# Gated delta rule, end of the mixer: order of the two output tiles, and two exchanged PSUM banks

## The edit

- VectorE: `output_taken(0)` and `head_outputs(0)` come ahead of `new_values(3)`, `head_sums(0)` ahead of `state_set(2)`; the low parts of the turned tile 0 come ahead of `output_taken(1)`; one weight split, `split_low(n0 + 20)`, moves from behind `state_set(1)` to behind `head_sums(1)`.
- TensorE: the last `chunk_output` comes behind the turning of tile 0.
- ScalarE: the copies of the turned tile 0 come ahead of both squares of tile 1.
- Tile 0's outputs of the two head groups exchange banks 0 and 1, and the wait for the last gate stands at the second group alone.

```diff
+    out_bank = lambda t, hh: 6 + hh if t else 1 - hh
...
             if c == 1:
-                done(gd_z, 3)
                 done(gd_qe, 3)
             for hh in range(2):
+                if c == 1 and hh:
+                    done(gd_z, 3)
                 done(gd_S, 2 * (c - 1) + hh)
                 for h in range(4 * hh, 4 * hh + 4):
-                    nc.tensor.matmul(ps[r, 6 * t + hh, h % 4 * P:(h % 4 + 1) * P], g_er[:, h, s], g_S[:, c % 2, h, :],
+                    nc.tensor.matmul(ps[r, out_bank(t, hh), h % 4 * P:(h % 4 + 1) * P], g_er[:, h, s], g_S[:, c % 2, h, :],
...
         state_reads(3)
-        for hh in range(2):
-            done(gd_vn, 4 + hh)
-            chunk_output(1, hh)
-        out_by_tiles(pe, i, xpass)
+        def last_outputs():
+            for hh in range(2):
+                done(gd_vn, 4 + hh)
+                chunk_output(1, hh)
+
+        out_by_tiles(pe, i, xpass, last_outputs)
...
         turned_over(0)
+        last_outputs()
         for r in range(3):
             rows(0, r)
         turned_over(1)
...
         output_squares(0, 1)
+        turned_scalar(act, xpass, 0)
         output_squares(1, 0)
-        turned_scalar(act, xpass, 0)
         output_squares(1, 1)
...
         state_set(1)
-        split_low(dve, n0 + 20)
         new_values(2)
+        head_sums(0)
         state_set(2)
-        head_sums(0)
-        new_values(3)
         done(gd_zg, 3)
         output_taken(0)
         head_outputs(0)
-        output_taken(1)
+        new_values(3)
         for half in range(2):
             turned_vector(dve, xpass, 0, half)
+        output_taken(1)
         head_sums(1)
+        split_low(dve, n0 + 20)
         head_outputs(1)
```

More of the change, by code:

```diff
@@ L2601, in chunk_output @@
                 for q, r in enumerate(CK):
-                    last = nc.tensor.matmul(ps[r, 6 * t + hh, h % 4 * P:(h % 4 + 1) * P], g_dec[r, t, h, :], g_value[r, t, h, :],
+                    last = nc.tensor.matmul(ps[r, out_bank(t, hh), h % 4 * P:(h % 4 + 1) * P], g_dec[r, t, h, :], g_value[r, t, h, :],
                                             start=(t == 0 and q == 0 and h == 4 * hh), stop=(h == 4 * hh + 3))
@@ L2688, in gdn_tensor, with out_by_tiles @@
         state_reads(3)
-        for hh in range(2):
-            done(gd_vn, 4 + hh)
-            chunk_output(1, hh)
-        out_by_tiles(pe, i, xpass)
-    def out_by_tiles(pe, i, xpass):
+        def last_outputs():
[3 more added lines that the diff above has]
+        out_by_tiles(pe, i, xpass, last_outputs)
+    def out_by_tiles(pe, i, xpass, last_outputs):
         following = prenorm_edge(2 * i + 1, xpass + 1)
@@ L2805, in output_squares @@
             for h in range(4 * hh, 4 * hh + 4):
-                last = nc.scalar.activation(g_junk[:, h, :], ps[:, 6 * t + hh, h % 4 * P:(h % 4 + 1) * P], ACT.Square,
+                last = nc.scalar.activation(g_junk[:, h, :], ps[:, out_bank(t, hh), h % 4 * P:(h % 4 + 1) * P], ACT.Square,
                                             accum_out=head_ss(i, t)[:, h:h + 1])
@@ L3017, in output_taken @@
                 hs = heads_of(hh)
-                taken.append(ch.mark(nc.vector.tensor_tensor(g_prod[t][:, hs, :], four(6 * t + hh), g_z[:, t, hs, :], ALU.mult)))
+                taken.append(ch.mark(nc.vector.tensor_tensor(g_prod[t][:, hs, :], four(out_bank(t, hh)), g_z[:, t, hs, :], ALU.mult)))
         def head_sums(t):
```

## The computation

```python
def step(s_st, xs):                                   # one chunk, all heads
    qi, kcd_i, val_i, attn_i, kst_i, gl_i = xs
    v_new = val_i - jnp.einsum('bhck,bhkv->bhcv', kcd_i, s_st)
    o = jnp.einsum('bhck,bhkv->bhcv', qi, s_st) + jnp.einsum('bhcs,bhsv->bhcv', attn_i, v_new)
    s_st = s_st * jnp.exp(gl_i)[..., None, None] + jnp.einsum('bhck,bhcv->bhkv', kst_i, v_new)
    return s_st, o
...
o = gated_delta_rule(q, k, v, g, beta)
o = rms_norm(o, norm_g) * jax.nn.silu(z.astype(jnp.float32))
return o.reshape(b, t, GDN_HEADS * GDN_DV).astype(h.dtype) @ w_out
```

## Baseline

| what | us |
|---|---|
| time, median of 3 runs (2433.36 to 2436.23) | 2434.01 |
| the profiled execution's own time | 2434.42 |
| its span | 2432.6 |
| TensorE, VectorE, ScalarE busy | 2365.7 (97%), 1481.2 (61%), 1100.9 (45%) |
| TensorE's wait before the turning of tile 0, first and second pass | 1.5 and 1.5 |
| TensorE's wait before the output product, first and second pass | 3.1 and 3.1 |
| one subtraction of new values, half the heads (two per chunk) | 0.68 |
| `output_taken(0)`, both halves; power of GpSimd for a tile's head norms | 1.29; 1.63 |

### Its profile

One profiled execution on the slowest core, in us unless ns is written; L12 is line 12 of the kernel. 1 busy time (PEld: TensorE's weight loads), 2 busy tenths in 40 slices (PEclk: granted clock), 3 DMA queues, 4 the chain that ended last, 5 costly groups with the idle time before them and its releaser, 6 DMA issues. The chain is left out here.

```text
span 2432.6 us, 42980 instructions
## 1 busy us (share of the span) xinstructions
PE 2365.7 (97%) x18882; PEld 2183.0 (90%) x18882; DVE 1481.2 (61%) x2004; ACT 1100.9 (45%) x1395; POOL 151.1 (6%) x177
## 2 busy tenths in 40 slices
PE   8999999999999999999999999999998999998998
PEld 8999889999999799989889999899997998997997
DVE  5457674565466754568565557755676555866654
ACT  4334743334336543365543345433465334664432
POOL 0100000020000000001210000100001000021000
PEclk9999999999999999999999999999999999999999
DMA  7757355566565365453255554555544555433653
GB/s 232 244 180 161 105 175 189 190 203 210 180 165 153 108 202 189 157 164 106 71 191 190 191 167 139 172 185 185 176 144 162 185 186 177 127 106 105 192 185 117
DMA packets 320810, 405.37 MB, mean 167 GB/s; under 512 B 48688, under 2 KB 281232, under 8 KB 320624
## 3 DMA queue, kind: packets, MB, share of 16 engines
q1 hardware_dynamic: 314960, 383.50, 50.0%
q0 software_dynamic: 5664, 19.13, 2.5%
HBM read 401.55 MB, written 1.05 MB: 166 GB/s over the span
## 5 line engine op out<-in xcount | busy, mean ns | idle before, releaser
L397 ACT CAST w_hi<-raw 128x2048 fp32r<-128x2048 f32 (+2 forms) x363 | 685.8, 1890 | 463.9 <-PE ps L412 404.3
L404 DVE TENSOR_TENSOR w_lo<-raw,w_hi 128x2048 fp32r<-128x2048 f32 (+2 forms) x363 | 815.1, 2270 | 128.4 <-ACT w_hi L397 128.2
L410 PE MATMUL ps<-aT_hi,w_hi 128*128 128x256 f32 x2840 | 809.1, 285 | 0.0
L411 PE MATMUL ps<-aT_lo,w_hi 128*128 128x256 f32 x2840 | 803.3, 283 | 0.0
L412 PE MATMUL ps<-aT_hi,w_lo 128*128 128x256 f32 x2840 | 803.3, 283 | 0.0
L410 PEld LDWEIGHTS ps<-aT_hi,w_hi 128*128 128x128 f32 x2840 | 542.1, 191 | 7.1 <-issue 1.9
L411 PEld LDWEIGHTS ps<-aT_lo,w_hi 128*128 128x128 f32 x2840 | 542.3, 191 | 4.2 <-issue 0.5
L412 PEld LDWEIGHTS ps<-aT_hi,w_lo 128*128 128x128 f32 x2840 | 542.1, 191 | 0.5
L410 PE MATMUL ps<-w_hi,h_hi 128*128 128x512 f32 x928 | 364.0, 392 | 6.1 <-DVE h_lo L1793 4.9
L411 PE MATMUL ps<-w_lo,h_hi 128*128 128x512 f32 x928 | 362.9, 391 | 0.0
L412 PE MATMUL ps<-w_hi,h_lo 128*128 128x512 f32 x928 | 361.7, 390 | 0.0
(11 more groups left out here) (372 smaller groups left out, 1897.9 us busy)
## 6 DMA issues: line engine op xcount, KB each, us to landing
raw<-in_mlp_w SPq DMA_DIRECT2D x128, 1024.0 KB, 5.3
raw<-in_ffn_wd SPq DMA_DIRECT2D x44, 1024.0 KB, 5.0
raw<-in_ffn_wg SPq DMA_DIRECT2D x43, 1024.0 KB, 5.3
raw<-in_ffn_wu SPq DMA_DIRECT2D x43, 1024.0 KB, 5.3
raw<-in_gdn_w_in SPq DMA_DIRECT2D x32, 1024.0 KB, 5.7
raw<-in_mlstm_w_in SPq DMA_DIRECT2D x12, 1024.0 KB, 5.4
raw<-in_diff_w_in SPq DMA_DIRECT2D x12, 1024.0 KB, 5.1
raw<-in_w_in SPq DMA_DIRECT2D x8, 1024.0 KB, 5.2
```

The source lines that it names most:

```text
L397: nc.scalar.copy(used_part(hi_slot(n), n), used_part(raw[:, n % RAW, :], n)).then_inc(hi_ready, 1)
L404: nc.vector.tensor_tensor(used_part(lo_slot(n), n), used_part(raw[:, n % RAW, :], n), used_part(hi_slot(n), n).bitcast(F32), ALU.subtract) ...
L410: nc.tensor.matmul(dst, l_hi, r_hi, start=start, stop=False)
L411: nc.tensor.matmul(dst, l_hi, r_lo, start=False, stop=False)
```

## Timing with the edit

Change in run time: -0.48%.

The changed kernel takes 2423.49 us, median of 7 runs (2420.36 to 2428.1), beside 2433.43 us for the kernel before (7 runs, 2430.57 to 2436.23). The ratio is 0.9952, with a 95% interval of 0.9943 to 0.9962: by the ratio 11.7 us less, between 9.2 and 13.9 us. The difference of the medians is 9.94 us; the interval covers both figures. The span of the profiled execution fell from 2432.6 to 2423.8 us.

A forecast was written before the change was run, and what follows sets the result against it. TensorE, busy 97%, was taken to be bound where it waits, by a chain through VectorE ending the twice-run delta rule. Gains of 8.4 us (4.2 a pass) and 1.2 us of clock, less 0.6 us, gave 2425.0 us, range 2421.0 to 2429.0.

The forecast's parts named there:

- The state set to the product: End of each delta-rule pass: output product begins about 5.4 us after the last state set, not 8.8; 3.4 us a pass.
- The banks: First state read: exchanged banks let it start without the last gate, saving 0.8 us of the 1.13 us hole.
- The clock: Output product's first nine matmuls, slow at 0.42 us each: shorter idling may return 1.7 us a pass; a third counted, 1.2 us.
- Hand-overs: New hand-overs made by the change: 0.6 us taken off the forecast gain.
- The moved weight split: VectorE's weight split, moved later: not needed until the fourth row of products.
- Tile 1's slack: End of each pass: tile 1 should be ready about 2 us before TensorE asks for it.
- The way to a slower kernel: GpSimd holds tile 0's heads, tile 1 keeps TensorE waiting 2 us more a pass: about 2439 us; chance of slower 0.02.

## Review

### Why the prediction was right in its time, and where it was off

The forecast was 2425.0 us, a gain of 9.0 us: 8.4 us at the end of two passes of the delta rule, on the chain from the last input matmul to the first output matmul, and 1.2 us of TensorE clock, less 0.6 us for new hand-overs between engines. Measured: 2423.49 us beside 2433.43 us, ratio 0.9952 (0.9943 to 0.9962). That the time lies so near the forecast is in part luck: the two passes gave 12.1 us, 3.1 us more than forecast, and the medians differ by 9.94 us.

**Main cause.** TensorE, busy 97% of the time, waited at the end of each pass for tile 0, and the change took the longer of its two waits away, 3.09 us before the output product, and the 1.13 us hole before the first state read. From the last input matmul to the first output matmul each pass took 20.64 us before and 16.32 us after. Of these 4.32 us, step by step, the exchanged banks alone gave 1.02 us, the new order on VectorE and ScalarE on top of them 1.54 us, and the last outputs behind the turning the last 1.75 us. With the clock counted, the two passes became 6.22 and 5.92 us shorter, 12.1 us together, which lies in the 9.2 to 13.9 us of the ratio's interval.

**The state set to the product: right.** I counted the heads of tile 0 at 2.55 us behind the last state set, the new values at 4.0, and the product at 5.4, where it was 8.8 us. The trace has 2.53, 3.83 and 5.49 us. The 3.09 us wait before the product vanished. With the outputs put back ahead of the turning the chain grew by 1.75 us a pass, so filling that wait with the outputs was worth most of their 1.96 us. With the low halves alone moved ahead of tile 1's outputs, in the old kernel, the product came 2.12 us a pass earlier. These gains do not simply add: TensorE's waits from the last state reads to the product, 4.63 us a pass in the old kernel (1.54 and 3.09), were 2.50 us with the low halves alone moved, 3.08 us with the whole change but the outputs' new place, and 1.41 us with all of it. With the outputs still ahead of the turning, 2.12 us of the 3.08 went to the last new values, which VectorE now makes behind tile 0's heads; so the new order on VectorE and the new place of the outputs belong together.

**The banks: right, a little low.** I counted 0.8 us for starting the first state read without the last gate. With the two banks exchanged and the gate's wait moved, and nothing else, the chain to the product was 1.02 us a pass shorter. In that kernel about half of it was lost again, as the slow clock lasted longer (0.50 and 0.56 us left, counted to the end of the product's third row); in the changed kernel the clock stayed up.

**The clock: mechanism right, size wrong.** This step missed: I counted a third, 1.2 us, of what the slow start of the product cost, and gave no reason for the third. The change gave all of it back: the product's first nine matmuls took 4.01 and 3.75 us before and 2.18 and 2.17 us after, 3.4 us in two passes. That it hangs on the wait is shown by 24 transposes placed in the old kernel's 3.09 us wait: the product started no earlier, but its nine matmuls took 2.19 and 2.17 us. In that kernel 1.54 and 0.47 us of waiting were left, and the granted share stayed at 1.00, 2.4 GHz; before, it was 0.50, 1.2 GHz, behind 1.54 and 3.09 us. The Trainium skill, page "TensorE: Matmul & The Clock Gate", Part 1, says that the default state is throttled and activity releases it. The traces agree: in the old kernel's second pass the share was 0.53 over the product's first nine matmuls (2216.60 to 2220.20) and 1.00 over the next eleven (2220.30 to 2222.50).

**Hand-overs: not there.** The 0.6 us that I took off for them found nothing to match it. With the 2.3 us more of clock and 0.2 us more of chain, this is why the two passes gave 12.1 us and not 9.0.

**The moved weight split: no loss to TensorE, as said, and no gain.** Put back in its old place it left the chain at 16.32 us.

**Tile 1's slack: too large.** I said tile 1 would be ready about 2 us before TensorE asks. Its heads ended at 2216.99 and TensorE turned at 2217.64: 0.65 us. GpSimd's power for tile 1 took 3.61 us, not 1.63 us, beside the moved split. It cost nothing here; with the split back in its old place the power took 1.63 us again, and tile 1 was ready 2.64 us ahead.

**The way to a slower kernel: did not come.** I named heads of tile 0 held up by GpSimd, and TensorE kept waiting by tile 1. GpSimd's power for tile 0 ended at 2203.88, and VectorE scaled the heads from 2205.15, right behind taking the outputs; before the turning of tile 1 TensorE did not wait.

What stays open: why the clock fell in one pass and not in the other with waits of 1.54 and 0.96 us in both, when only the low halves had been moved in the old kernel; what the heads of tile 0 ahead of the last new values give by themselves, as no kernel had that alone; and how much of the 9.94 us between the medians is scatter of the clock elsewhere.

### What to carry to other kernels

When a busy engine waits for one tile, look at what its supplier does ahead of that tile for another one, and put work that the busy engine owes anyhow into the wait. Cost such a wait with what follows it: here the 3.1 us wait of TensorE, behind one of 1.5 us, cost 1.6 to 1.9 us more in slow matmuls (2.1 and 2.4 us with the banks exchanged and the wait still there), and useful or even useless work in it gave that back. A shorter wait is no guarantee: with 0.96 us in its place the clock still fell in one pass of two. Judge a change of a few microseconds in the stretch where it acts, since the clock's falls elsewhere move the total by as much.

### What the runs showed of the hardware that was not expected

GpSimd's small power (128x8) more than doubled, from 1.63 to 3.61 us, when VectorE's split ran beside it, in both passes. GpSimd of the kernel after (timeline), where the second power starts 0.17 us behind the split of 2211.68 to 2213.96:

```profile
2202.24 1.64 POOL L2448 TENSOR_TENSOR small<-small 128x8 f32<-128x8 f32 x1 [6.65 <-DVE small L3031]
...
2211.85 3.61 POOL L2448 TENSOR_TENSOR small<-small 128x8 f32<-128x8 f32 x1 [7.69 <-DVE small L3031]
```

The same engine with the split put back in its old place:

```profile
2211.37 1.63 POOL L2448 TENSOR_TENSOR small<-small 128x8 f32<-128x8 f32 x1 [7.69 <-DVE small L3031]
```

The power ended 1.50 us after the split did (2215.46 less 2213.96), about the 1.63 us that it takes undisturbed, so it seems to have hardly worked until the split was through. The Trainium skill, page "SBUF — State Buffer", section "Who interferes with whom", says that a VectorE instruction with two SBUF inputs contends with a GpSimd instruction that reads SBUF. The Trainium skill, page "SBUF — State Buffer", section "Summary: rules for kernel authors", says that the second one to issue is then blocked until the first has finished. The trace agrees, with 3.61 us beside 1.63 us: the split, with two inputs in SBUF, was first.
